# Rotary half-exchange moved from matmuls to transfers within SBUF, with six projection banks

## What was changed

The matmul with `rmat` and its two banks go. In its place SyncE issues two transfers of 64 partitions for each chunk, from `qc16` to a new SBUF tile `qr16`, which exchange the upper and the lower 64 partitions. For that the features of a chunk are laid out by halves (first halves of both heads, then second halves), by permuted columns of `w_in` and rows of the constants; the sign goes into the sine table. `tb` reads `qr16` (bf16, SBUF) in place of `rot_ps` (f32, PSUM), two groups after its chunk in place of one; `o16` comes four groups after in place of three, and stores six in place of five. The freed PSUM makes `pj_ps` six banks. Attention loads q and k by heads, in two transfers of 64 partitions.

```diff
-NXT, NCH, NSO, NSG, NPJ, NKP = 4, 5, 6, 4, 4, 2
+NXT, NCH, NSO, NSG, NPJ, NKP = 4, 5, 6, 4, 6, 2
...
+        qr16=[sb(f"qr16_{i}", [128, TB], BF16) for i in range(NCH)],
...
+    def wait_halves_swapped(e, k):
+        e.wait_ge(d_qr[k % NCH], 32 * (k // NCH + 1))
...
-        def norm_and_rotate(k):
+        def mean_squares(k):
             e.wait_ge(s_sq, k + 1)
             if k >= 2:
                 e.wait_ge(s_lnv, k - 1)
             e.matmul(ms_ps[k % 2][:], lhsT=bones_sb[:], rhs=sq16[k % NCH][:], start=True, stop=True).then_inc(s_ms, 1)
-            e.wait_ge(s_qc, k + 1)
-            if k >= 2:
-                e.wait_ge(s_tb, k - 1)
-            e.matmul(rot_ps[k % 2][:], lhsT=rmat_sb[:], rhs=qc16[k % NCH][:], start=True, stop=True).then_inc(s_rot, 1)
...
             if k >= NCH:
-                e.wait_ge(s_rot, k - NCH + 1)
+                wait_halves_swapped(e, k - NCH)
...
         def rotate_sin(n, i):
             k = chain(n, i)
-            e.wait_ge(s_rot, k + 1)
+            wait_halves_swapped(e, k)
             if k >= NCH:
                 e.wait_ge(s_tc, k - NCH + 1)
-            e.tensor_tensor(out=tb[k % NCH][:], in0=rot_ps[k % 2][:], in1=sinb[n % 2][:], op=ALU.mult).then_inc(s_tb, 1)
+            e.tensor_tensor(out=tb[k % NCH][:], in0=qr16[k % NCH][:], in1=sinb[n % 2][:], op=ALU.mult).then_inc(s_tb, 1)
...
-            if after_chunk:
-                rotate_sin(n, GROUPS[g - 1][2])
             if kind == "qk":
                 rotate_cos(n, g, i)
-                if i >= 3:
-                    normalise(n, i - 3)
+                if i >= 2:
+                    rotate_sin(n, i - 2)
+                if i >= 4:
+                    normalise(n, i - 4)
...
             elif kind == "gate" and i == 0:
-                for x in range(NQK - 3, NQK):
+                for x in range(NQK - 2, NQK):
+                    rotate_sin(n, x)
+                for x in range(NQK - 4, NQK):
                     normalise(n, x)
...
+        def swap_halves(k):
+
+            e.wait_ge(s_qc, k + 1)
+            if k >= NCH:
+                e.wait_ge(s_tb, k - NCH + 1)
+            for p in (0, 64):
+                e.dma_start(out=qr16[k % NCH][p:p + 64, :], in_=qc16[k % NCH][64 - p:128 - p, :]).then_inc(d_qr[k % NCH], 16)
...
             if kind == "qk":
+                swap_halves(chain(n, i))
                 if i == (6 if n == 0 else 0) and n + 1 < NTB:
                     load_tables(n + 1)
-                if i >= 5:
-                    store_qk(n, i - 5)
+                if i >= 6:
+                    store_qk(n, i - 6)
...
-            if c < 4:
-                src = T["KTs"][0][64 * (c // 2):64 * (c // 2) + 64, ks]
-                e.dma_start(out=Kc[sl][0:64, ks], in_=src).then_inc(d_k[sl], 16)
-                e.dma_start(out=Kc[sl][64:128, ks], in_=src).then_inc(d_k[sl], 16)
-            else:
-                e.dma_start(out=Kc[sl][:, ks], in_=T["KTs"][c - 3][:, ks]).then_inc(d_k[sl], 16)
-            e.dma_start(out=Qc[sl][:], in_=T["QTs"][c][:, W * w:W * w + W]).then_inc(d_q[sl], 16)
+            for h in range(2):
+                src = of_head(T["KTs"][0], c // 2) if c < 4 else of_head(T["KTs"][c - 3], h)
+                e.dma_start(out=Kc[sl][64 * h:64 * h + 64, ks], in_=src[:, :, ks]).then_inc(d_k[sl], 16)
+            for h in range(2):
+                e.dma_start(out=Qc[sl][64 * h:64 * h + 64, :],
+                            in_=of_head(T["QTs"][c], h)[:, :, W * w:W * w + W]).then_inc(d_q[sl], 16)
...
+def features():
+
+    return np.arange(128).reshape(2, 2, 32).transpose(1, 0, 2).reshape(-1)
...
+    sinT = np.ascontiguousarray((sin[:, idx] * np.where(np.arange(128) < 64, -1, 1)).T.astype(np.float32))
```

More of the change, by code:

```diff
@@ L71, in build_nc @@
     bones = dt("bones", [128, 128], BF16, "ExternalInput")
-    rmat = dt("rmat", [128, 128], BF16, "ExternalInput")
     ident = dt("ident", [128, 128], BF16, "ExternalInput")
@@ L98, in build_nc @@
         P = project(nc, sem, sems, dict(x=x, w_in=w_in, gain_b=gain_b, gvec=gvec, cosT=cosT, sinT=sinT, bones=bones,
-                                        rmat=rmat, ident=ident, QTs=QTs, KTs=KTs, GTs=GTs, VAs=VAs, VBs=VBs), PB)
+                                        ident=ident, QTs=QTs, KTs=KTs, GTs=GTs, VAs=VAs, VBs=VBs), PB)
         A = attend(nc, sem, sems, dict(masks=masks, sinks_rep=sinks_rep, w_out=w_out, QTs=QTs, KTs=KTs, GTs=GTs,
@@ L147, in projection_buffers @@
         w16=sb("w16", [128, 8, E_IN], BF16), gainb=sb("gainb", [128, D], F32), gv=sb("gv", [128, 4], F32),
-        bones_sb=sb("bones_sb", [128, 128], BF16), rmat_sb=sb("rmat_sb", [128, 128], BF16),
-        ident_sb=sb("ident_sb", [128, 128], BF16),
+        bones_sb=sb("bones_sb", [128, 128], BF16), ident_sb=sb("ident_sb", [128, 128], BF16),
         xt=[sb(f"xt{i}", [128, D], F32) for i in range(NXT)],
@@ L163, in projection_buffers @@
         tr_ps=tr_ps, pj_ps=[ps(f"pj_ps{i}", [128, TB]) for i in range(NPJ)],
-        ms_ps=[ps(f"ms_ps{i}", [128, TB]) for i in range(2)], rot_ps=[ps(f"rot_ps{i}", [128, TB]) for i in range(2)])
+        ms_ps=[ps(f"ms_ps{i}", [128, TB]) for i in range(2)])
 def project(nc, sem, sems, T, B):
-    w16, gainb, gv, bones_sb, rmat_sb, ident_sb = (B[n] for n in ("w16", "gainb", "gv", "bones_sb", "rmat_sb", "ident_sb"))
+    w16, gainb, gv, bones_sb, ident_sb = (B[n] for n in ("w16", "gainb", "gv", "bones_sb", "ident_sb"))
     xt, xs16, junk16, ss, rstd, xsT = (B[n] for n in ("xt", "xs16", "junk16", "ss", "rstd", "xsT"))
-    cosb, sinb, sq16, qc16, rinv, ta, tb, tc = (B[n] for n in ("cosb", "sinb", "sq16", "qc16", "rinv", "ta", "tb", "tc"))
+    cosb, sinb, sq16, qc16, qr16, rinv, ta, tb, tc = (
+        B[n] for n in ("cosb", "sinb", "sq16", "qc16", "qr16", "rinv", "ta", "tb", "tc"))
     o16, kp16, g16, vst, vast = (B[n] for n in ("o16", "kp16", "g16", "vst", "vast"))
-    tr_ps, pj_ps, ms_ps, rot_ps = (B[n] for n in ("tr_ps", "pj_ps", "ms_ps", "rot_ps"))
+    tr_ps, pj_ps, ms_ps = (B[n] for n in ("tr_ps", "pj_ps", "ms_ps"))
     d_w, d_ident, d_gain = sems("d_w", len(WCOLS)), sem("d_ident"), sem("d_gain")
     d_xt, d_cs = sems("d_xt", NXT), sems("d_cs", 2)
-    d_const = sem("d_const")
+    d_const, d_qr = sem("d_const"), sems("d_qr", NCH)
     d_o16, d_kp, d_g16, d_vst = sems("d_o16", NSO), sems("d_kp", NKP), sems("d_g16", NSG), sems("d_vst", 2)
@@ L181, in project @@
     s_ss, s_ln, s_rs, s_xs16 = sem("s_ss"), sem("s_lnss"), sem("s_rstd"), sem("s_xs16")
-    s_pj, s_ms, s_rot = sem("s_pj"), sem("s_ms"), sem("s_rot")
+    s_pj, s_ms = sem("s_pj"), sem("s_ms")
     s_sq, s_qc, s_lnv, s_rinv = sem("s_sq"), sem("s_qc"), sem("s_lnv"), sem("s_rinv")
@@ L300, in tensor @@
             if g and GROUPS[g - 1][1] == "qk":
-                norm_and_rotate(chain(n, GROUPS[g - 1][2]))
+                mean_squares(chain(n, GROUPS[g - 1][2]))
     def scalar(e):
@@ L321, in square_and_copy @@
             if k == 0:
-                e.wait_ge(d_const, 3 * 16)
+                e.wait_ge(d_const, 2 * 16)
             if k >= NCH:
@@ L452, in vector @@
         for g, (n, kind, i) in enumerate(GROUPS):
-            after_chunk = g and GROUPS[g - 1][1] == "qk"
             if kind == "vb":
@@ L547, in sync @@
             load_x(k)
-        for dst, src in ((gv, "gvec"), (bones_sb, "bones"), (rmat_sb, "rmat")):
+        for dst, src in ((gv, "gvec"), (bones_sb, "bones")):
             e.dma_start(out=dst[:], in_=T[src]).then_inc(d_const, 16)
@@ L573, in sync @@
                 if i == 0:
-                    for x in range(NQK - 5, NQK):
+                    for x in range(NQK - 6, NQK):
                         store_qk(n, x)
@@ L692, in scores @@
             if k == 0 or JOBS[k - 1].u != J.u:
-                e.wait_ge(d_k[sl], 16 * sum(2 if v % 8 < 4 else 1 for v in range(sl, J.u + 1, 2)))
-                e.wait_ge(d_q[sl], 16 * (J.u // 2 + 1))
+                e.wait_ge(d_k[sl], 32 * (J.u // 2 + 1))
+                e.wait_ge(d_q[sl], 32 * (J.u // 2 + 1))
             if k >= 2:
@@ L955, in sync @@
     def sync(e, first):
+        of_head = lambda t, h: t.rearrange("(t h i) s -> h t i s", t=2, h=2)[h]
         v_rows = lambda m: T["VBs"][:, m - 1, :] if m else T["VAs"]
@@ L1119, in _consts @@
     cosT = np.ascontiguousarray(cos[:, idx].T)
-    sinT = np.ascontiguousarray(sin[:, idx].T)
+    sinT = np.ascontiguousarray((sin[:, idx] * np.where(np.arange(128) < 64, -1, 1)).T.astype(np.float32))
     bf = ml_dtypes.bfloat16
@@ L1140, in _consts @@
     masks = np.stack([np.stack([tiles[i], tiles[i]], axis=1) for i in range(NMASK)]).astype(bf)
-    head = np.arange(128) // 64
+    head = features() // 64
     bones = ((head[:, None] == head[None, :]).astype(np.float32) / 64.0).astype(bf)
[L1143 to L1151, removed]
+    return dict(cosT=cosT, sinT=sinT, masks=masks, bones=bones, ident=np.eye(128, dtype=np.float32).astype(bf))
 def kernel(x, norm_gain, w_in, q_norm_a, k_norm_a, sinks_a, q_norm_b, k_norm_b, w_out):
@@ L1162 @@
```

(7 more changed lines are left out.)

## The computation

```python
hdn = rmsnorm(x, norm_gain)                       # x: (8, 4096, 1024) float32
proj = einsum("bsd,de->bse", hdn, w_in)           # 3328 features: q, k, v, gate of two mixers
q_a = rope(rmsnorm(q_a per head), pos); k_a = rope(rmsnorm(k_a per head), pos)     # head_dim 64
q_b = rope(rmsnorm(q_b per head), pos); k_b = rope(rmsnorm(k_b per head), pos)
# rope: t1, t2 = halves of a head;  [t1*cos - t2*sin, t2*cos + t1*sin]
o_a = banded_attention(q_a, k_a, v_a, 127, sinks) * silu(g_a)
o_b = dilated_attention(q_b, k_b, v_b) * silu(g_b)          # patterns (128,1) (512,4) (2048,16)
x = x + einsum("bse,ed->bsd", concat(o_a, o_b), w_out)
```

## The kernel as it stood

| | before |
|---|---|
| median of 3 runs | 988.41 us (985.59 to 997.58) |
| profiled execution: its time, span of its slowest core | 989.29 us, 987.7 us |
| spans of the 8 cores | 961.0 to 987.7 us |
| PE / DVE / ACT / POOL busy | 803.3 / 646.2 / 632.3 / 360.2 us |
| longest shares of the chain that ended last | PE 41%, issue 15%, ACT 14%, DMA 14%, DVE 10% |
| POOL `tc<-ta,tb` (L481), x104 | mean 1317 ns |
| DVE `ta<-pj_ps,gv,cosb` (L411), x104 | mean 741 ns |
| QTs<-o, issue to landing (128 KB) | median 3.9 us |

### Its profile

One profiled execution on the slowest core, in us unless ns is written; L12 is line 12 of the kernel. 1 busy time (PEld: TensorE's weight loads), 2 busy tenths in 40 slices (PEclk: granted clock), 3 DMA queues, 4 the chain that ended last, 5 costly groups with the idle time before them and its releaser, 6 DMA issues.

```text
span 987.7 us, 23444 instructions; the slowest of 8 cores (961.0 to 987.7 us)
## 1 busy us (share of the span) xinstructions
PE 803.3 (81%) x7405; PEld 433.6 (44%) x7456; DVE 646.2 (65%) x782; ACT 632.3 (64%) x950; POOL 360.2 (36%) x266
## 2 busy tenths in 40 slices
PE   1976798999999999999975677776667877797997
PEld 1432343443433444344443455554455655542443
DVE  2662394876949587694936478887667887832333
ACT  3762676677677667766769777888997988700000
POOL 3551164473635547373724442233441111200000
PEclk9987899999999999999989687888898989998999
DMA  9999575382634537147168896543777658079997
GB/s 178 164 203 163 119 129 138 90 176 61 159 112 118 152 92 170 44 91 178 56 182 218 176 230 164 134 132 89 194 197 190 168 148 203 3 216 303 301 308 235
DMA packets 188583, 157.64 MB, mean 160 GB/s; under 512 B 121008, under 2 KB 165040, under 8 KB 187952
## 3 DMA queue, kind: packets, MB, share of 16 engines
q1 hardware_dynamic: 156224, 116.24, 49.7%
q0 software_dynamic: 16208, 13.11, 8.4%
q10 hardware_dynamic: 16032, 26.78, 8.2%
HBM read 109.42 MB, written 48.23 MB: 160 GB/s over the span
## 4 chain that ended last, share of the span: by engine, by line
PE 41%; issue 15%; ACT 14%; DMA 14%; DVE 10%; POOL 3%; ACTq 1%; SPq 1%; DVEq 1%; POOLq 0%
PE pj_ps L252 18%; ACT Pb L830 6%; PE st_ps L1050 5%; PE ol_ps L1050 5%; DMA w<-w_in 4%; DMA MTs<-Mx 4%; PE ol_ps L765 4%; PE pj_ps L272 3%; DMA GTs<-g 3%; DVE tot L886 2%; PE st_ps L704 2%; PE rot_ps L264 2%; DVE tb L419 2%; ACT junk L308 2%; DVE Pb L866 2%
## 5 line engine op out<-in xcount | busy, mean ns | idle before, releaser
L252 PE MATMUL pj_ps<-xsT,w 128*128 128x512 bf16 x1314 | 312.4, 390 | 14.1 <-DVE vst L434 8.6
L830 ACT ACTIVATE Pb<-st_ps 128x1024 bf16<-128x1024 f32 (+1 forms) x236 | 226.4, 1012 | 38.8 <-PE st_ps L704 37.6
L481 POOL TENSOR_TENSOR tc<-ta,tb 128x512 f32<-128x512 f32 x104 | 136.7, 1317 | 215.2 <-DVE tb L419 215.2
L765 PE MATMUL ol_ps<-Pb,V 128*64 128x128 bf16 (+1 forms) x1616 | 155.0, 253 | 66.8 <-DVE M L896 38.0
L252 PEld LDWEIGHTS pj_ps<-xsT,w 128*128 128x128 bf16 x1344 | 130.9, 100 | 175.5 <-issue 32.5
L411 DVE SCALAR_TENSOR_TENSOR ta<-pj_ps,gv,cosb 128x512 f32<-128x512 f32 x104 | 77.0, 741 | 116.5 <-ACT qc L329 116.2
L765 PE MATMUL ol_ps<-Pb,ones_sb 128*64 128x128 bf16 (+1 forms) x1616 | 151.8, 249 | 0.0
L765 PEld LDWEIGHTS ol_ps<-Pb,V 128*64 128x64 bf16 x1616 | 97.9, 120 | 108.5 <-issue 103.0
L866 DVE TENSOR_TENSOR Pb<-Pb,mask_b 128x1024 bf16<-128x1024 bf16 (+1 forms) x172 | 115.8, 693 | 40.3 <-ACT Pb L830 39.7
L426 DVE TENSOR_TENSOR o<-tc,rinv 128x512 bf16<-128x512 f32 x104 | 132.8, 1289 | 5.7 <-DMA QTs<-o 5.7
L704 PE MATMUL st_ps<-Qc,Kc 64*128 64x128 bf16 (+1 forms) x1616 | 108.4, 252 | 34.5 <-ACT Pb L830 30.1
(11 more groups left out here) (51 smaller groups left out, 884.0 us busy)
## 6 DMA issues: line engine op xcount, KB each, us to landing
x<-x SPq DMA_DIRECT2D x128, 128.0 KB, 4.8
out<-acc ACTq DMA_DIRECT2D x128, 128.0 KB, 4.3
xt<-x SPq DMA_DIRECT2D x120, 128.0 KB, 4.0
QTs<-o SPq DMA_DIRECT2D x64, 128.0 KB, 3.9
GTs<-g ACTq DMA_DIRECT2D x64, 128.0 KB, 3.7
Qc<-QTs SPq DMA_DIRECT2D x16, 512.0 KB, 7.4
Gc<-GTs SPq DMA_DIRECT2D x16, 512.0 KB, 5.8
w<-w_in POOLq DMA_DIRECT2D x13, 512.0 KB, 27.1
```

Source lines behind the costliest of these rows:

```text
L252: i = e.matmul(pj(g)[:], lhsT=w16[:, dc, col:col + 128], rhs=xsT[n % 2][:, dc, :], start=(dc == 0), stop=(dc == 7))
L481: e.tensor_tensor(out=tc[cs][:], in0=ta[cs][:], in1=tb[cs][:], op=ALU.add).then_inc(s_tc, 1)
L765: i = e.matmul(at(ol[p, t, :]), lhsT=ones_sb[:] if t else v[h], rhs=pb[:, h, col:col + width], start=begin, stop=J.last and col + width == ...
L830: e.activation(out=Pb[k % NP][:, :, J.col0:], in_=st_ps[k % 2][:, :, J.col0:], func=AF.Exp).then_inc(s_exp, 1)
```

## Timing with the edit

Run time went up by 24.6%.

| | before | after |
|---|---|---|
| median | 988.9 us | 1233.69 us (1227.04 to 1238.04) |
| ratio, 95% interval | | 1.2462 [1.2397, 1.2527] |
| span of the slowest core in the profiled execution | 987.7 us | 1225.4 us |
| first to last score matmul of attention, that core | 505.7 to 857.6 us | 523.9 to 1094.1 us |

The kernel became 245 us slower, against a forecast of 976 us. The last row says where: attention, whose arithmetic is untouched, went from 352 to 570 us. Its first score matmul comes only some 18 us later.

What follows compares the result with a forecast made beforehand. In the projection, VectorE was taken to pace the chunks and TensorE the gates. Per block, 5 us gain, 3.5 stall, 1 for tb and 1.5 fewer TensorE waits made -2, some -13 over seven blocks: 976 us, range 948 to 1006.

Steps and rivals of the forecast that it cites:

- the first one: Projection, about 59 us a block: the change acts there, with VectorE setting the pace of the chunks and TensorE of the gates.
- The step on the one SyncE queue: Projection: swaps issued behind a k store, transpose and x issues land late; VectorE stalls 3 to 4 us in most blocks.
- The step on the two added projection banks: Projection: two gate groups, estimated at 1.73 us each, slip under VectorE's work, a gain of 3.5 us per block.
- The term for `tb` out of SBUF: Projection, VectorE: tb reading SBUF alone is stretched by GpSimd, as o seems to be; a cost of 1 us per block.
- The net of the blocks: Projection: -5 + 3.5 + 1, less about 1.5 of TensorE's waits, or -2 us per block; some -13 us over seven.
- The way to the other side that the prediction named: Projection: swaps late for many chunks, VectorE waits 4 us more per block, 1010 us; slower by over 2% had 0.22.

## Review

### Why the prediction was wrong

The prediction was 976 us, a gain of 1.3%; the kernel took 1233.69 us, 24.6% more than before. The step that failed is the first one: it said that the change acts in the projection, and so put attention's new loads of q and k at nothing, without a reason. They cost about 229 us.

- **The main cause is the shape of those loads.** With the features laid out by halves, a head's rows lie in two runs of 32, and attention now reads them through a view [2, 32, columns]. A transfer whose outermost axis is 2 was carried by two of the sixteen DMA engines: while nothing else ran, the DMA share was 0.13 at 52 GB/s, and in the stretch shown q landed 29.5 us after its issue where the median had been 7.4 us. TensorE waited 233.8 us ahead of its score matmuls. Exchanging the two axes of the view, so that the outermost is 32, with equal bytes, rows and number of transfers, brought the kernel from 1233.69 to 1004.25 us; giving the kernel before only such a view with a 2 outermost brought that from 989 to 1211.09 us. The shape is worth 229 us taken out and 222 us put in. The loads move the same bytes as before; it was their shape that had to be costed.
- The Trainium skill states this rule on its page "DMA: Bandwidth & Descriptors", in the section "Why a DMA increments its semaphore by 16 and not by 1": the number of engines is the largest one up to 16 that divides the length of the slowest axis longer than 1 on both sides. The share of 0.13 with an axis of 2, and landings back at 8.4 us with an axis of 32, agree with it. Its section "Rules for kernel authors" asks for an outermost axis that is a multiple of 16. The trace does not name the engines, so which two they were is not seen here.
- **The load also blocked the queue.** An issue of the gates had taken a median of 0.72 us (6.64 us at most, right behind other large loads); now, behind the loads of q and k, it took 7.9 us (18.3 at most), and SyncE's issuing became 42% of the chain that ended last. With the outermost axis of 32 the median was 0.49 us, and in the kernel before with an axis of 2 it was 8.3 us. So the loads of the next unit, on sixteen engines or on two, also began late. The stall comes and goes with the axis of 2; what in the issue waits was not tried by itself.
- **The step on the one SyncE queue was right in its mechanism and in what it cost.** It said that the store of k, waiting for GpSimd's reorder, would hold up the swaps behind it and cost VectorE 3 to 4 us in most blocks. With `tb` freed of all waits for the swaps a block took 53.9 us in place of 57.2, that is 3.3 us; storing k two chunks later, and nothing else, gave back 2.8 us per block. The first of these two leaves the exchange of halves out of the result. That the cost came out is in part luck: with the axis of 32 the slowest core showed sixteen such waits, 48.1 us between 110 and 490 us, or about 7 us per block, and freeing them gave back only half of that.
- **The step on the two added projection banks was right, a little large:** 3.5 us per block were counted, and going back from six banks to four cost 2.7 us.
- **The start-up was missing from the sum.** The seven blocks were counted, the first block was not. There VectorE waited 22.3 us for swaps in the first 110 us on the slowest core; the copy of `va`, which ends the block's q, k and v, came at 96.6 us in place of 87.4, so 9 us were lost once. Without the waits it came at 89.3 us, and with the stores of k two chunks later at 89.5 us, so most of this too hung on those stores.
- **The term for `tb` out of SBUF was too small.** It was 1 us per block. With the axis of 32 the mean of `tb` was 950 ns against 680 before, but `o`, the product behind it, fell from 1289 to 1092 ns (means of the whole run); the two together rose by 0.07 us a chunk, or 1 us per block. That fits only while the stalls stand between them: with k stored later the two rose by 0.19 us a chunk, and with no waits by 0.20, or 2.5 to 2.6 us per block. The traces of the projection, on the slowest core each, bear out that GpSimd stretches `tb`: read from PSUM it took 0.68 us also where a sum of GpSimd overlapped more than half of it, and read from SBUF (axis of 32) a median of 1.10 us there and 0.68 us where GpSimd did nothing.
- **The net of the blocks had the wrong sign, by little.** The forecast was -2 us per block (14 us over seven blocks, where 13 were written); with the axis set right it was +0.5. Since the stalls cost 3.3 us of that, the gains came to 2.8 us, where the forecast, without stalls, makes 5.5. Of the 2.7 us that are missing, the term for `tb` makes about 1.6 and the banks 0.8; these are estimates from the numbers above, and the rest stays open.
- **Of the 15 us that remain with the axis of 32, about half lie in attention.** In the mean of the eight cores the first score matmul came at 507.2 us in place of 497.9, 9.3 us later, and attention itself took 358.2 us in place of 348.6; in the three kernels that were changed further it took 354 to 359 us. Its loads of q are still twice as many and half as large as before, and the granted clock in attention was 0.86 against 0.88. No run takes this apart.

The way to the other side that the prediction named, late swaps in each block at 1010 us, is close to the 1004.25 us that the kernel takes without the shape of the loads, though half of the loss there is in attention. That the kernels with the stores of k later (978.51 us) and with no waits (974.36 us) lie near the forecast of 976 us is no merit of it, since its sum had the stalls in it. The kernel's 1233.69 us lie far beyond it, through a part of the diff that the argument had passed over.

### What to carry to other kernels

When a layout changes, read every transfer that sees it, and look at the length of the outermost axis of its views, not only at bytes and rows: with 2 outermost the same 256 KB ran on two of sixteen engines, and exchanging two axes gave back 229 us. In a queue that is worked off in order, a short transfer that an engine waits for should stand ahead of stores that wait for other engines; moving those stores two places back was worth 26 us. A low DMA share while everything waits for DMA is the sign to look for.

### What the runs showed of the hardware that was not expected

- While loads on two DMA engines were under way, the issue of others in their queue took longer: that of the 512 KB load of gates went from a median of 0.72 us to 7.9 (longest 6.64 and 18.3), and its landing from 5.8 us to 12.7.
- The granted clock of TensorE stood at 0.50, the 1.2 GHz level of its two levels, in the ten microseconds in which no engine ran (833 to 843 us), and the mean of the slowest core's run fell from 0.928 to 0.845. The score matmuls' mean went only from 252 to 257 ns, so the clock carried little of the loss.
- A swap of 64 KB within SBUF landed 2.5 us after its issue (median of 208); that alone is less than the two chunks of slack (by the means of `ta`, `tb` and `o`, about 2.8 us a chunk), and the late issue made the stalls.
